# Two placements in a chunked state-space stage: a clamp as Relu on ScalarE, and half of a weight stream's low parts on GpSimd

### What is the reference?

```python
(z_s, xbc, dt_s, qkv, z_d, b_d, a_d, gate_s, gate_d) = jnp.split(u @ w_in[l], split_points, axis=-1)
...
a_cum = jnp.cumsum(log_a, axis=2)                      # log_a = dt * a, a < 0
seg = a_cum[:, :, :, None] - a_cum[:, :, None, :]
decay = jnp.where(causal, jnp.exp(jnp.where(causal, seg, 0.0)), 0.0)
cb = jnp.einsum("bclgn,bcsgn->bclsg", Cc, Bc)
y_diag = jnp.einsum("bclsg,bclsgh,bcsghp->bclghp", cb, decay, xdt)
chunk_states = jnp.einsum("bclgn,bclgh,bclghp->bcghpn", Bc, decay_to_end, xdt)
y_off = jnp.einsum("bclgn,bcghpn,bclgh->bclghp", Cc, states_in, jnp.exp(a_cum))
```

### What was edited?

The clamp min(ac - col, 0) on VectorE (eight instructions of 128x128 a side and group) becomes Relu(col - ac) on ScalarE, and the exponential that follows takes scale -1. Every other block's low part in `mix_c` goes to GpSimd, which now walks the groups beside these blocks rather than before them.

```diff
@@ Kernel
         self.ssm = [tuple(line(f"ssm{side}_{e}", steps) for e, steps in (
-            ("pe", ("cb", "turned", "state", "y")), ("act", ("ea", "dec", "state")),
-            ("dve", ("clamped", "xd", "bt", "cb", "xe", "w", "skip", "z")), ("pool", ("cs",)))) for side in range(2)]
+            ("pe", ("cb", "turned", "state", "y")), ("act", ("ea", "gaps", "dec", "state")),
+            ("dve", ("xd", "bt", "cb", "xe", "w", "skip", "z")), ("pool", ("cs",)))) for side in range(2)]
@@ weight_plan
-    shared = [k.stage[f"{n}{l}"] for n in ("mix_a", "mix_b", "up_in") for l in range(L)]
+    shared = [k.stage[f"{n}{l}"] for n in ("mix_a", "mix_b", "mix_c", "up_in") for l in range(L)]
+def pool_beside(k, w, name, chain, lead, pieces):
+    beside(lambda b: pool_block(k, w), *k.stage[name], chain, lead, pieces)
@@ act_ssm
+    if g == 0:
+        nc.scalar.wait_ge(k.small_dve.sem, k.small_dve.on(r // SG, "cols"))
     if r:
         nc.scalar.wait_ge(pe.sem, pe.on(r - 1, "y"))
     nc.scalar.activation(per_head(b.cs), per_head(b.ac)[:, :, P:S], FN.Exp).then_inc(act.sem, act.one(r, "ea"))
-    nc.scalar.wait_ge(dve.sem, dve.on(r, "clamped"))
-    nc.scalar.activation(b.w, b.w, FN.Exp).then_inc(act.sem, act.one(r, "dec"))
+    for h in range(HN):
+        for t in range(2):
+            o = slice(h * S + t * P, h * S + t * P + P)
+            ins = nc.scalar.activation(b.w[:, o], b.ac[:, o], FN.Relu, scale=-1.0, bias=scol(k, "ac", t, b.h0 + h))
+    ins.then_inc(act.sem, act.one(r, "gaps"))
+    nc.scalar.wait_ge(act.sem, act.on(r, "gaps"))
+    nc.scalar.activation(b.w, b.w, FN.Exp, scale=-1.0).then_inc(act.sem, act.one(r, "dec"))
@@ dve_ssm
-    nc.vector.wait_ge(b.ac_in, 16 * (r // 2 + 1))
-    for h in range(HN):
-        for t in range(2):
-            o = slice(h * S + t * P, h * S + t * P + P)
-            ins = nc.vector.tensor_scalar(b.w[:, o], b.ac[:, o], scol(k, "ac", t, b.h0 + h), 0.0, ALU.subtract,
-                                          ALU.min)
-    ins.then_inc(dve.sem, dve.one(r, "clamped"))
@@ pool_mixer1
-    for _ in ssm_groups(pool_ssm, None, k, l):
-        pass
-    for part in ("mix_c", "branch_s", "branch_d", "mix_out"):
+    pool_beside(k, w, f"mix_c{l}", ssm_groups(pool_ssm, None, k, l), 2, beside_heads)
+    for part in ("branch_s", "branch_d", "mix_out"):
```

More of the change, by code:

```diff
@@ L1696, in act_ssm @@
     nc.scalar.activation(per_head(b.cs), per_head(b.ac)[:, :, P:S], FN.Exp).then_inc(act.sem, act.one(r, "ea"))
-    nc.scalar.wait_ge(dve.sem, dve.on(r, "clamped"))
-    nc.scalar.activation(b.w, b.w, FN.Exp).then_inc(act.sem, act.one(r, "dec"))
+    for h in range(HN):
[5 more added lines that the diff above has]
+    nc.scalar.activation(b.w, b.w, FN.Exp, scale=-1.0).then_inc(act.sem, act.one(r, "dec"))
     if side == 1 and g + 2 < SG:
         for pe, act, dve, pool in k.ssm:
-            nc.scalar.wait_ge(act.sem, act.on(r, "ea"))
-            nc.scalar.wait_ge(dve.sem, dve.on(r, "clamped"))
+            nc.scalar.wait_ge(act.sem, act.on(r, "gaps"))
         act_rows_in(k, r // SG, g + 2)
```

### What did one profiled run look like?

One profiled execution on the slowest core, in us unless ns is written; L12 is line 12 of the kernel. 1 busy time (PEld: TensorE's weight loads), 2 busy tenths in 40 slices (PEclk: granted clock), 3 DMA queues, 4 the chain that ended last, 5 costly groups with the idle time before them and its releaser, 6 DMA issues.

```text
span 2621.6 us, 50185 instructions
## 1 busy us (share of the span) xinstructions
PE 2405.8 (92%) x21244; PEld 2325.7 (89%) x21244; DVE 1642.1 (63%) x2542; ACT 1279.2 (49%) x1876; POOL 335.0 (13%) x182
## 2 busy tenths in 40 slices
PE   8998989977999999999799869999889899878998
PEld 8998878976999999989689769999877899867997
DVE  6655655676676566556556775766555775565774
ACT  5446533543554454465336435544434664435653
POOL 0003312410000000033114200000000340001420
PEclk9999989988999999999899979999997999978998
DMA  6655611641556565557116525666541566422663
GB/s 212 184 181 160 181 34 66 189 149 57 185 181 188 180 192 185 185 146 204 39 32 203 153 68 170 190 191 199 157 123 49 153 195 185 131 73 72 196 187 109
DMA packets 393884, 388.93 MB, mean 148 GB/s; under 512 B 25447, under 2 KB 390973, under 8 KB 392381
## 3 DMA queue, kind: packets, MB, share of 16 engines
q1 hardware_dynamic: 390128, 371.45, 46.7%
q10 hardware_dynamic: 3532, 14.28, 1.6%
HBM read 384.46 MB, written 1.17 MB: 147 GB/s over the span
## 4 chain that ended last, share of the span: by engine, by line
PE 74%; DVE 15%; ACT 7%; issue 3%; DMA 1%; POOL 0%; ACTq 0%; SPq 0%; DVEq 0%
PE psum L703 21%; PE psum L704 21%; PE psum L705 21%; DVE w_lo L544 3%; ACT w_hi L535 3%; PE psum L1305 3%; DVE psum L950 2%; DVE ssm_w L1719 1%; ACT psum L929 1%; PE psum L1640 1%; PE psum L2463 1%; PE psum L1817 1%; DVE pad L938 1%; PE psum L1370 1%; PE psum L1365 1%
## 5 line engine op out<-in xcount | busy, mean ns | idle before, releaser
L703 PE MATMUL psum<-x_hi,w_hi 128*128 128x256 f32 (+1 forms) x3936 | 1130.1, 287 | 50.7 <-DVE x_lo L779 27.3
L544 DVE TENSOR_TENSOR w_lo<-raw,w_hi 128x1024 fp32r<-128x1024 f32 (+2 forms) x610 | 729.4, 1204 | 633.6 <-ACT w_hi L535 631.6
L704 PE MATMUL psum<-x_lo,w_hi 128*128 128x256 f32 (+1 forms) x3936 | 1113.1, 283 | 0.0
L705 PE MATMUL psum<-x_hi,w_lo 128*128 128x256 f32 (+1 forms) x3936 | 1112.6, 283 | 0.0
L535 ACT CAST w_hi<-raw 128x1024 fp32r<-128x1024 f32 x720 | 722.5, 1024 | 328.6 <-PE psum L705 308.1
L703 PEld LDWEIGHTS psum<-x_hi,w_hi 128*128 128x128 f32 (+1 forms) x3936 | 757.9, 193 | 63.5 <-issue 37.9
L704 PEld LDWEIGHTS psum<-x_lo,w_hi 128*128 128x128 f32 (+1 forms) x3936 | 755.2, 192 | 2.8 <-issue 1.0
L705 PEld LDWEIGHTS psum<-x_hi,w_lo 128*128 128x128 f32 (+1 forms) x3936 | 755.7, 192 | 0.4
L544 POOL TENSOR_TENSOR w_lo<-raw,w_hi 128x1024 fp32r<-128x1024 f32 x110 | 272.2, 2475 | 1812.1 <-ACT w_hi L535 1812.1
L703 PE MATMUL psum<-hid_hi,w_hi 128*128 128x256 f32 x1056 | 295.8, 280 | 0.7 <-DVE hid_lo L2636 0.7
L704 PE MATMUL psum<-hid_lo,w_hi 128*128 128x256 f32 x1056 | 295.7, 280 | 0.0
(11 more groups left out here) (320 smaller groups left out, 2959.4 us busy)
## 6 DMA issues: line engine op xcount, KB each, us to landing
raw<-in_w_in SPq DMA_DIRECT2D x448, 256.0 KB, 3.1
raw<-in_ffn_w_in SPq DMA_DIRECT2D x352, 256.0 KB, 3.4
raw<-in_ffn_w_out SPq DMA_DIRECT2D x176, 256.0 KB, 3.2
raw<-in_w_up SPq DMA_DIRECT2D x176, 256.0 KB, 3.3
raw<-in_w_down SPq DMA_DIRECT2D x88, 256.0 KB, 3.1
raw<-in_ssm_w_branch SPq DMA_DIRECT2D x64, 256.0 KB, 3.2
ssm_spread<-row_scratch ACTq DMA_DIRECT2D x8, 1024.0 KB, 5.0
raw<-in_dn_w_branch SPq DMA_DIRECT2D x32, 256.0 KB, 3.1
```

Of the source, the lines that this page charges most:

```text
L544: eng.tensor_tensor(k.lo[b % RING][:, 0:n], k.raw[b % RING][:, 0:n], k.hi[b % RING][:, 0:n].bitcast(F32), ALU.subtract).then_inc(k.lo_made ...
L703: nc.tensor.matmul(out, wh, xh, start=start, stop=False, skip_group_check=True)
L704: nc.tensor.matmul(out, wh, xl, start=False, stop=False, skip_group_check=True)
L705: return nc.tensor.matmul(out, wl, xh, start=False, stop=stop, skip_group_check=True)
```

### How fast was the old version?

| what | value |
|---|---|
| median time | 2620.87 us |
| the profiled execution's own time / its span | 2623.18 us / 2621.6 us |
| TensorE matmul busy | 2405.8 us (92%) |
| VectorE busy | 1642.1 us (63%) |
| ScalarE busy | 1279.2 us (49%) |
| GpSimd busy | 335.0 us (13%) |
| mean of one `w_lo` on VectorE / on GpSimd (L544) | 1204 ns / 2475 ns |
| chain that ended last: PE / DVE / ACT | 74% / 15% / 7% |
| share of `ssm_w` L1719 in that chain | 1% on the page, 1.5% in the full list |

### What happened to the run time?

The edit saved 1.1% of the run time.

The changed kernel takes 2586.32 us (median of four runs, 2580.49 to 2592.82) where the kernel before took 2618.47 in the same comparison: a ratio of 0.9886, with a 95% interval of 0.9866 to 0.9905, so 1.1% or 32 us faster.

A forecast was written before the change was run, and what follows sets the result against it. The prediction took VectorE's chain of low part, clamps and small operations to bound the state-space stage, not TensorE. Saving 4 us or a little more in each of eight groups, 32 to 38 us, gave 2587 us, range 2573 to 2606.

The forecast's parts named there:

- What bounds the stage: State-space stage: not bound by TensorE, which works 20.0 of 30 us; the chain runs on VectorE, which works 22.7.
- The Relus are on the new chain: ScalarE, each group: sixteen Relus of 0.23 to 0.28 us, 3.7 to 4.5 us, between the exponentials of both sides.
- The state no longer waits for the clamps: TensorE does quarter-blocks between state and output meanwhile; output begins near 614 instead of 618.07, 4 us a group or more.
- GpSimd's low parts cost nothing: GpSimd in the stage: low parts take twice VectorE's time, but should cost nothing; its other work is 4.5 of 30 us.
- two blocks ahead: Reason given for GpSimd's low parts costing nothing: they are made two blocks before they are needed.
- The sum: Both layers' stages: 4 us a group or a little more, eight groups, 32 to 38 us, all on the path.
- The rival: ScalarE: each Relu costs 0.5 us with column bias, chain 12 us a group, high parts delayed, 2630 us; slower given 0.03.

### Why was the prediction right, and which of its terms was wrong?

**The main cause is the clamps leaving VectorE.** With the Relus on ScalarE as the only change the kernel took 2574.1 us against 2616.71 (ratio 0.9841, 42.6 us less). A group of heads is done in two sides. Before, VectorE ran the clamps of each side, 2.57 and 2.58 us, in front of the small operations that the state product needs, and the exponential behind the clamp waited on ScalarE for each set. Now ScalarE does both sides in 8.0 us without waiting for VectorE, while VectorE makes the operands and TensorE the state and two quarter-blocks. TensorE's waits for the state's operand (`ssm_xe`) fell from 26.2 to 6.1 us in the first layer's stage. From the end of ScalarE's high part to the output product it went from 12.9 to 8.3 us in the third group of that layer.

**What bounds the stage: right.** It was said that TensorE waits on VectorE here. In the first layer's stage its idle time was 31.0 us, 26.2 of them waits for VectorE's operand of the state product, and fell to 19.8 with the change.

**The Relus are on the new chain: right, their size a little low.** A Relu of 128x128 was estimated at 0.23 to 0.28 us from activations without a column operand. It lasts 0.384 to 0.392 us, and eight take 2.44 in a row, so 4.9 us a group rather than 3.7 to 4.5. With the Relus done twice, 39.7 us more of them in all, the kernel was 38.5 us slower than with the full change, so nearly all that is added counts. The Trainium skill (ScalarE: Activation LUTs, section "What ACT_TABLE_LOAD costs") has 280 ns + 0.833 ns for each column of an ACTIVATE whose bias is a 128x1 operand, and an overlap of some 93 ns between neighbours. For 128 columns that is an estimate of 387 ns, and 2.44 us for eight; the trace agrees, with a median of 387 ns and 2.44 us.

**The state no longer waits for the clamps: right, and worth about half of the clamps' gain.** With the clamps still on VectorE, but behind the state's operand, the kernel took 2597.93 us, 18.8 below before; in the same traces the clamps took 5.6 us less, since half of them no longer met GpSimd's multiply. The other half of the 42.6 us came only with the clamps off VectorE. One wait was left out of the prediction: the state product also needs its side's first exponential. With the clamps behind the operand TensorE waited 9.8 us for it in the first layer's stage, since that exponential stands on ScalarE behind the other side's clamp; after the change it waited 3.9, up to 3.27 at once, behind the other side's Relus.

**GpSimd's low parts cost nothing: wrong.** They were argued from "two blocks ahead" and GpSimd's idle time. Taken out of the full change, they give 12.2 us in the medians (of two comparisons) and 6.6 in the two stages (198.2 to 191.6). Being two blocks ahead doesn't help where the engine's own order puts the low part behind multiplies that wait for another engine: in the fourth group of each layer TensorE stood 3.3 us for it, and 2.5 us for another in the first. And while they ran VectorE was slower: in the first group one of VectorE's own low parts took 2.53 us where it takes 1.22, and `ssm_xe` up to 1.5 where it takes 0.42. Done alone, with the clamps on VectorE, they brought a ratio of 1.0003: 19.5 us of low parts less on VectorE, but clamps that took 52.9 us in all instead of 40.2, up to 5.8 a set.

**The sum: right in size, and its closeness in part luck, since two errors of opposite sign nearly cancel.** The forecast was 4 us a group; the stages show 30.6 / 8 = 3.8. But it was put down to the clamps with GpSimd at zero. Measured apart, the clamps give 4.6 a group (37.2 us over eight) and GpSimd takes back 0.8 (6.6 over eight). The prediction also left out the clock: TensorE's granted clock in the first layer's stage was 0.84 before, where it idled 31.0 us, 0.90 after, with 19.8 us idle, and 0.95 with the Relus alone, with 17.3. That was worth 3.9 us of matmul time in this layer after the change. The clock was not varied by itself.

**The rival** (0.5 us a Relu, 12 us a group on ScalarE, 2630 us) didn't occur, but it was the right danger. With the Relus doubled ScalarE's run was 12.9 us a group (606.32 to 619.27 in the third) and the kernel took 2624.85.

### What carries over to other kernels?

Price an operation that is moved by the form that it will have on the new engine, column operands included, and ask what the next product needs first: here moving the clamp behind the state's operand, with no engine changed, already gave 18.8 us. An idle engine is not free. Its instructions run in its own order, so work put on GpSimd must not stand behind something that waits for the chain, and VectorE instructions that run beside it can lose much of what was taken off VectorE (here 12.7 of 19.5 us). When a change has two halves, time each alone: here one half was worth 42.6 us, and the other nothing by itself and minus 7 to minus 12 beside the first.

### What did the runs show of the hardware?

VectorE and GpSimd hold each other up. The same eight clamps (SBUF to SBUF, float32, with a column operand) took 1.65 us with GpSimd idle, 2.67 beside one GpSimd multiply of 1.36 us, 4.80 beside the end of a low part and one multiply, and 5.80 beside its two multiplies and one low part; a single clamp of 0.27 us lasted up to 1.31 us in the kernel before and 2.41 with the low parts there, about the length of one GpSimd instruction. `ssm_xe`, which multiplies a tile in SBUF by columns, took 0.417 us at the median in the full change, but 1.43 in the first group beside a low part of GpSimd and 1.515 beside its multiplies; in the kernels without GpSimd's low parts it never took over 0.419. `ssm_xd`, whose tile comes from PSUM, never took over 0.421 us in the full change (median 0.415), a low part of GpSimd beside it included. The Trainium skill (GPSIMD Engine Reference, section "1. Specifications") names the SBUF interfaces as shared with VectorE, with contention for VectorE instructions in a 2-port perf mode or with two SBUF inputs. The traces agree for `ssm_xe`, which has two SBUF inputs, and for `ssm_xd`, which has one and was not slowed. The clamps read one tile in SBUF and were slowed; whether the mode they run in is the reason, no run here shows.

GpSimd's times spread as well: in the stages of the full change its low parts took 2.34 to 3.39 us, and its multiply of 128x512 1.26 to 1.80 in the full change and 1.35 to 2.17 before.

TensorE's granted clock was lower where TensorE waited longer. In the second group of the first layer, before the change, TensorE waited 3.41 us for the second side's state product; the granted clock fell from 1.00 (2.4 GHz) to 0.50 (1.2 GHz) during this wait, the two quarter-blocks behind it ran at 0.50, and one matmul took 0.41 us. With the Relus alone TensorE waited 0.83 us there, the clock stayed at 1.00, and one matmul took 0.28. Busy time in the two stretches (us of TensorE, its weight load, VectorE, ScalarE, GpSimd; then clock and DMA), before and then with the Relus alone:

```profile
586.60:588.90 2.30, 2.30 (x13) 2.28 (x11) 1.91 (x2) 1.32 (x2) 0.00 (x0) 0.50 0.63 249
```

```profile
575.50:577.00 1.50, 1.50 (x13) 1.31 (x11) 1.50 (x1) 1.47 (x6) 0.50 (x1) 1.00 0.04 11
```

The length of the last wait alone doesn't decide it: with the Relus alone the clock was low in the first group too (0.41 us a matmul), behind waits of 0.81 and 0.83 us.
